# Hybrid decoder layer on one core: constant matmuls, the gate sums, the x1 term and the last scatter moved

### Which function is being tuned?

```python
sc = silu(c)
mod = sc @ w_ada + b_ada              # shift_a, scale_a, gate_a, shift_f, scale_f, gate_f
h = rmsnorm(x, g_attn) * (1 + scale_a) + shift_a
proj = h @ w_in + b_in                # q, k, v of 8 MoBA heads; q of 8 window heads, 2 kv heads
o = concat(moba(...), sliding_window(...))
x = x + gate_a * (o @ w_out + b_out)  # x1 in the kernel
h = rmsnorm(x, g_ffn) * (1 + scale_f) + shift_f
for e in range(32):                   # combine: softmax over the 4 best of the router
    y = (clip(u) + 1) * (g * sigmoid(1.702 * g)) @ w_down[e] + b_down[e]
    out = out + combine[:, e:e + 1] * y
x = x + gate_f * out
return rmsnorm(x, g_final)
```

### What was edited?

There are four parts.

1. The constant matmuls between the halves of strips 2 and 3 go. One group of four now stands ahead of strip 0, one ahead of the transposes of x, and the group behind `mod_total(3)` has eight instead of four.
2. `gate_total` moves into the gate products of the first expert, in front of the second half of their second chunk. ScalarE copies each total to SBUF, and GpSimd adds the bias row and multiplies b_down. VectorE has a new wait in front of `take_y`.
3. `begin_totals` adds b_down's part alone. x1 is added in the last pass, one of four tiles in each expert, behind its gate products.
4. The last expert's scatter of column half 0 stood in the middle of its second down chunk. It now stands behind all of its products.

```diff
@@ gpsimd
+            pool.wait_ge(same_in, 16 * 6)
+            for i in (10, 11):
+                pool.wait_ge(gate_copied, i - 9)
+                g = gates[:, 1, (i % 2) * CW:(i % 2 + 1) * CW]
+                pool.tensor_tensor(g, gate_strips[i % 2], g, ALU.add).then_inc(ada_taken, 1)
+            pool.wait_ge(ada_taken, 4)
+            pool.wait_ge(bdown_in, 16)
+            pool.tensor_tensor(bdown_sb, bdown_sb, gates[0:NE, 1, :], ALU.mult).then_inc(bdown_ready, 1)
@@ scalar
             last.then_inc(xT_act, 1)
+            for i in (10, 11):
+                a.wait_ge(mod_sums, i - 5)
+                a.activation(gate_strips[i % 2], gate_bank[i][:, :], ACT.Copy).then_inc(gate_copied, 1)
             a.wait_ge(comb_turned, 1)
@@ vector, experts
+                    v.wait_ge(ada_taken, 4)
                     wait_experts(v, it, e, 5)
@@ vector, ahead of the loops
-            for i in (10, 11):
-                v.wait_ge(mod_sums, i - 5)
-                g = gates[:, 1, (i % 2) * CW:(i % 2 + 1) * CW]
-                v.tensor_tensor(g, gate_bank[i][:, :], g, ALU.add).then_inc(ada_taken, 1)
             v.wait_ge(routed, 1)
-            v.wait_ge(ada_taken, 4)
-            v.wait_ge(bdown_in, 16)
-            v.tensor_tensor(bdown_sb, bdown_sb, gates[0:NE, 1, :], ALU.mult).then_inc(bdown_ready, 1)
@@ tensor, mod_strips
                     if k % HT == 0:
-                        if i >= 2:
-                            keep_clock(2 if k else 1, bank[7])
                         wait_half(pe, n, k // HT)
@@ tensor, head
             pe.wait_ge(sc_ready, 1)
+            pe.wait_ge(consts, 5)
+            keep_clock(1, bank[6])
             mod_strips(0)
-            pe.wait_ge(consts, 5)
             pe.wait_ge(line_copied, 1)
+            keep_clock(1, bank[7])
...
             mod_total(3)
-            keep_clock(1, bank[7])
+            keep_clock(2, bank[7])
@@ tensor, products
+                        if totals and c == 1 and k == HT:
+                            gate_total(10)
+                            gate_total(11)
@@ tensor, begin_totals
-                        pe.matmul(total[t][c][:, :], ident[:, :], x_rows[:, t, cols], start=False, stop=False)
+
+            def add_x1(t, c):
+
+                cols = slice(c * CW, (c + 1) * CW)
+                pe.matmul(total[t][c][:, :], ident[:, :], x_rows[:, t, cols], start=False, stop=False)
@@ tensor, experts
-                        gate_total(10)
-                        gate_total(11)
+                    if closing:
+                        add_x1(*divmod(e, 2))
...
-                            if ending and c == 1 and k == HT:
-                                pe.wait_ge(y_first, it * EPB + EPB)
-                                pe.wait_ge(gT_ready, it * 2 + 2)
-                                scatter((0,), True)
@@ tensor, end
+            pe.wait_ge(y_first, bodies * EPB)
+            pe.wait_ge(gT_ready, bodies * 2)
+            scatter((0,), True)
             pe.wait_ge(y_ready, bodies * EPB)
             scatter((1,), True)
```

More of the change, by code:

```diff
@@ L199, in build @@
         mod_ready, ada_rows, ada_taken = sem("mod_ready"), sem("ada_rows"), sem("ada_taken")
-        gate_strips_taken = sem("gate_strips_taken")
+        gate_strips_taken, gate_copied = sem("gate_strips_taken"), sem("gate_copied")
         strips_taken, mod_sums = sem("strips_taken"), sem("mod_sums")
@@ L1243, in turn_act, with products @@
                 last.then_inc(act_turned, 1)
-            def products(e, it, g, banks, second_half):
+            def products(e, it, g, banks, second_half, totals=False):
                 odd = e % 2
@@ L1296, in experts @@
                     second_half = (xT_act, 1) if opening and e == 0 else (xT_ready, half_of_xT + 1)
-                    products(e, it, 0, (G, G), None if odd else second_half)
+                    products(e, it, 0, (G, G), None if odd else second_half, opening and e == 0)
                     if opening and e == 0:
```

### What does the profiler show before the change?

The page is one execution under the profiler, slowest core; times in us unless marked ns, Lnnn a source line. Parts: engine busy times, 40 slices in busy tenths (PEclk is TensorE's granted clock), DMA queues, the critical chain, the costliest instruction groups (busy, mean ns, idle before and its releaser), DMA issues.

```text
span 1109.5 us, 19579 instructions
## 1 busy us (share of the span) xinstructions
PE 1030.0 (93%) x8228; PEld 681.6 (61%) x8228; DVE 336.1 (30%) x941; ACT 117.8 (11%) x279; POOL 1.4 (0%) x12
## 2 busy tenths in 40 slices
PE   5999998999999999998989898977999998989897
PEld 2768545667666666665656565644666665656564
DVE  1564835313131313131313131310313221313132
ACT  2112632000100010001000000000000000000002
POOL 0000000000000000000000000000000000000000
PEclk9999999999999999999999999997999999999999
DMA  9999839999999999999999999999999999999994
GB/s 375 401 422 396 353 114 376 425 427 387 426 427 427 427 429 428 428 429 429 428 429 429 428 429 429 428 424 425 428 427 426 429 428 428 429 426 426 428 425 170
DMA packets 39835, 450.61 MB, mean 406 GB/s; under 512 B 5558, under 2 KB 8296, under 8 KB 10344
## 3 DMA queue, kind: packets, MB, share of 16 engines
q1 hardware_dynamic: 38672, 447.56, 95.9%
q10 hardware_dynamic: 1112, 2.31, 0.6%
HBM read 448.39 MB, written 1.47 MB: 405 GB/s over the span
## 4 chain that ended last, share of the span: by engine, by line
PE 61%; DMA 35%; DVE 2%; issue 2%; ACT 0%; SPq 0%; DVEq 0%
DMA ring<-w_experts 34%; PE bank L1265 24%; PE bank L1348 13%; PE bank L1230 5%; PE bank L987 4%; PE bank L1107 2%; PE bank L1221 2%; PE bank L1242 1%; PE bank L1036 1%; DMA ring<-w_head 1%; PE bank L941 1%; PE bank L1261 1%; PE bank L928 1%; PE bank L1316 1%; PE bank L1050 0%
## 5 line engine op out<-in xcount | busy, mean ns | idle before, releaser
L1265 PE MATMUL bank<-ring,late 128*64 128x256 f32 x4096 | 483.2, 383 | 43.4 <-DMA ring<-w_experts 28.3
L1265 PEld LDWEIGHTS bank<-ring,late 128*64 128x64 f32 x4096 | 289.3, 137 | 192.4 <-issue 38.6
L1348 PE MATMUL bank<-ring,late 128*64 128x256 f32 x2048 | 240.2, 383 | 9.4 <-DMA ring<-w_experts 9.4
L1348 PEld LDWEIGHTS bank<-ring,late 128*64 128x64 f32 x2048 | 142.9, 137 | 93.3 <-issue 16.1
L822 DVE TENSOR_TENSOR late<-bank,gates 64x256 f32<-64x256 f32 x128 | 54.0, 422 | 166.3 <-PE bank L1348 165.4
L842 DVE TENSOR_SCALAR late<-bank 128x256 f32<-128x256 f32 x64 | 27.2, 425 | 236.0 <-PE bank L1265 236.0
L835 DVE TENSOR_SCALAR late<-bank 128x512 f32<-128x512 f32 x32 | 22.1, 691 | 217.8 <-PE bank L1265 217.8
L514 ACT ACTIVATE late<-late 128x512 f32<-128x512 f32 x32 | 20.1, 630 | 520.3 <-DVE late L835 520.3
L1221 PEld LDWEIGHTS bank<-late,x_rows 128*128 128x128 f32 x544 | 62.0, 192 | 7.0 <-issue 6.2
L1221 PE MATMUL bank<-late,x_rows 128*128 128x128 f32 x544 | 65.3, 278 | 0.0
L1230 PE MATMUL bank<-late 128*128 128x256 f32 x256 | 59.7, 386 | 1.0 <-DVE late L822 1.0
(11 more groups left out here) (178 smaller groups left out, 435.5 us busy)
## 6 DMA issues: line engine op xcount, KB each, us to landing
ring<-w_experts SPq DMA_DIRECT2D x190, 2048.0 KB, 32.2
ring<-w_head SPq DMA_DIRECT2D x36, 1024.0 KB, 19.9
ring<-w_experts SPq DMA_DIRECT2D x4, 1024.0 KB, 32.9
late<-bias_lines SPq DMA_DIRECT2D x1, 2048.0 KB, 33.8
x_rows<-x SPq DMA_DIRECT2D x2, 512.0 KB, 4.7
gates<-b_ada_row SPq DMA_DIRECT2D x2, 512.0 KB, 20.2
ring<-w_kv SPq DMA_DIRECT2D x2, 512.0 KB, 17.1
out<-late SPq DMA_DIRECT2D x4, 256.0 KB, 2.1
```

What stands on the lines that cost most here:

```text
L1265: last = pe.matmul(to[half * SLOTS:(half + 1) * SLOTS, c * QW:(c + 1) * QW], xT_e[:, e // 2 % 2, k, odd * SLOTS:(odd + 1) * SLOTS], ring[: ...
L1348: last = pe.matmul(to[rows * SLOTS:(rows + 1) * SLOTS, :], actT[:, blk * P + part * SLOTS:blk * P + (part + 1) * SLOTS], ring[:, n % RING, ...
```

### How fast was the old version?

| what | value |
|---|---|
| median of 3 runs | 1108.42 us (1106.94 to 1109.55) |
| the profiled execution | 1111.27 us |
| its span, first to last instruction | 1109.5 us |
| outside its span | 1.8 us |
| TensorE busy | 1030.0 us, 93% of the span |
| VectorE busy | 336.1 us, 30% |
| ScalarE busy | 117.8 us, 11% |
| GpSimd busy | 1.4 us, 12 instructions |
| moved by DMA | 450.61 MB, 406 GB/s over the span |

### What did the forecast say?

Weight loads were taken to bound the kernel, TensorE's savings counting only where they advance loads or shorten the tail. 6.4 + 2.0 + 2.7 + 0.95 = 12.05 us off the 1108.4 us median gave 1096.4 us, range 1093.0 to 1101.5.

### What happened to the run time?

Change in run time: -0.84%.

The changed kernel took 1099.26 us (median of 4, 1098.57 to 1100.32) against 1108.56 us (median of 4, 1106.94 to 1109.55) of the kernel before: ratio 0.9916, 95% interval 0.9902 to 0.9930, so 9.3 us less (7.8 to 10.9). The forecast was 12.0 us less and 1096.4 us, with 1093.0 to 1101.5 as its range: direction and range hold, and the gain is 2.7 us smaller. The profiled executions are 1111.27 us before and 1098.57 us after. That is 12.7 us, nearly the forecast's sum, and part of what has to be explained is why this pair agrees with it and the medians do not.

The account below looks back on a forecast made before the run.

Parts of the forecast that it names:

- the term of 6.4 us: Head, part 1: moving the constant matmuls out of the strips saves 6.4 us, all of it passing through to the load stream.
- both its bounds, 5.2 and 7.0: Part 1: 5.2 us from removed matmuls at the trace's clock; at most 7.0 before TensorE's first w_kv product meets w_kv's landing.
- up to 3.6 us, of which it counted 1.2: Head: the new groups close idle gaps, so the clock rises earlier and the transposes, first total and strip 1 run faster.
- clock falls back: Rival, head strips: without constant matmuls the clock drops, the projection starts 1.8 us later, 1104.6 us in all; chance 0.06.
- Predicted 2.3 us earlier: Opening expert, part 2: TensorE's transposes of G start 2.3 us earlier, since gate totals sit inside the products and sums leave VectorE.
- 1.4 us against 2.0: Part 2: 2.0 us of load time regained from 188 to 211 us, bounds 0 and 2.6, the lower covering a later slot release.
- 1.6 and not 2.7 us in the time: Part 3: x1 leaving begin_totals lets a load out earlier, regaining all 2.7 us lost from 250 to 262 us; bounds 0 and 2.7.
- "Cost nothing" in the last pass: Last pass, part 3: the moved x1 matmuls hide in TensorE's waits for weights; small margin, 1 us the price without it.
- where 0.95 was predicted: Kernel end, part 4: the column-0 scatter fills TensorE's idle before the column-1 scatter, saving 0.95 us, bounds 0.4 and 1.0.
- A low clock through the whole projection: Rival, Q projection: the lower clock holds throughout, doubling its 14.05 us of work, 10.2 us slower, 1118.6 us; chance 0.04.
- The stream's idle times: Rival, load stream: its idle times don't shrink, parts 2 and 3 give 0 to 1 us, 1100.5 us; partial case 0.19.
- VectorE's ada steps: Rival, head: VectorE's ada steps bind before the first w_kv product; if stream idle stayed too, 1107 to 1109 us; chance 0.05.

Follow-up runs that it names:

- a_noearly: The changed kernel without the two new groups of constant matmuls ahead of strip 0 and of the transposes: 1099.76 us, ratio 0.9922 to the kernel before.
- p2_gate: The kernel before with part 2 alone (gate totals inside the products, sums on GpSimd): 1106.96 us, ratio 0.9987.
- p3_x1: The kernel before with part 3 alone (x1 added in the last pass): 1107.16 us, ratio 0.9986.
- p4_scatter: The kernel before with part 4 alone (last scatter behind all products): 1107.87 us, ratio 0.9992.
- after2: The changed kernel run and profiled once more with no line changed: 1100.50 us, ratio 0.9922 to the kernel before.
- a_kvfirst: The changed kernel with the bias-line load split so that w_kv goes ahead of its second half: 1098.46 us, ratio 0.9905 to the kernel before.
- b_all: The changed kernel with the edits of a_kvfirst, a_totback and a_x1early together: 1099.67 us, ratio 0.9907 to the kernel before.
- p1_kv: The kernel before with part 1 and with w_kv loaded ahead of the second half of the bias lines: 1105.74 us, ratio 0.9965.
- p1_head: The kernel before with part 1 alone (constant matmuls of the head moved): 1105.94 us, ratio 0.9969.
- a_totback: The changed kernel with the gate totals again behind the first expert's gate products, sums kept on GpSimd: 1099.75 us, ratio 0.9918 to the kernel before.
- a_x1early: The changed kernel with the four x1 products in the last pass's first two experts, none in the last two: 1099.65 us, ratio 0.9917 to the kernel before.
- b_keep3: b_all plus one group of four constant matmuls between the halves of strip 3: 1097.77 us, ratio 0.9893 to the kernel before.

### Why the prediction came out as it did

**Part 1: the edits did what was said, the size was wrong.** This is the step that failed: the term of 6.4 us, with both its bounds, 5.2 and 7.0; measured were 3.4 us (2.0 to 4.8). It was worked out from one execution of the kernel before, with its late rise of the clock. The upper bound was 102.96 - 96.0 and comes to some 3 to 4 us in the traces with an early rise. Three other traces with the same head have w_kv's first user at 98.75, 99.12 and 100.43 instead of 102.96. The end point was right: with the changed strips and the old order of loads the user stands between 95.98 and 98.19 in six traces (a_noearly among them), and in three of them TensorE waited there for w_kv until about 96.2. The means are 99.4 for the three and 96.8 for the six, 2.7 us apart, and alone the part measured 3.4. The prediction took the late rise for the kernel's own and the earlier one for a gain of the new groups, up to 3.6 us, of which it counted 1.2. But three of four executions of the old head rose early without them, and there is then nothing to gain. Of the 6.4 us, then, some 3 hang on a state of the clock in the one profile, which most of the other traces don't have. How many of the timed executions had it is not known; with before's own trace in it the mean of the old head is 100.3, and 3.5 us above 96.8. Whether the new groups make a late rise rarer stays open (none of nine against two of five). The profiled pair shows 102.96 - 96.56 = 6.4 us to the digit, but by a late rise in before and a fall of the clock in after; so the projection's start at 35.26, where 35.2 was forecast, is luck. One pair of traces would have confirmed a wrong reason.

The same holds for the sum. The prediction noticed that the profiled execution stood 2.85 us above the median and subtracted the full 12.05 from the median. The late clock was probably part of that excess. Had its 3 us been taken out, the forecast would have been near 1099.4. This is argued and not shown: the profiled executions of p2_gate, p3_x1 and p4_scatter, with the early rise, were 1.7, 3.3 and 3.1 us below their medians, so they are no typical ones either.

**The rival "clock falls back" came true in part.** In after, after2, a_kvfirst and b_all the granted clock fell to 0.50 at about 28 us, inside strip 3, behind idle times of 0.8 us for VectorE's copy and, in after2, a_kvfirst and b_all, of 0.5 to 0.7 us for the strip's second half, and in p1_kv at 30.5. It put w_kv's user at 98.4 us at the latest, 2.2 us behind the landing of the old order near 96.2, and does not cost the 8.2 of the rival (1104.6 against 1096.4): it came once and late, in strip 3, and with the old order w_kv's landing would have stopped TensorE anyway. In the traces of p1_head, a_totback, a_x1early and a_noearly, with the same strips, it did not fall there. In the first three TensorE waited 1.8 to 2.2 us for w_kv instead, and the clock then stood at 0.50 for 3.4 us behind that wait. The Trainium skill, TensorE: Matmul & The Clock Gate, section "A second HAM failure mode: psum-queue depth-cycling", says that short idles between groups of matmuls can make the clock swing. This case's traces agree in part: the clock fell once in the head's strips in five of nine executions, with 0.50 granted from 28.0 to 34.8 us in after, and in four it did not. It also fell in p2_gate, which has the old strips with their constant matmuls (37.6 to 41.0 us). Why one execution falls and the next does not is open.

**Part 2: right on TensorE, smaller in the loads.** Predicted 2.3 us earlier, found 2.0; the sums took 1.25 us each against the upper end of 2.3 that was taken, and hid as said. Alone the part measured 1.4 us against 2.0. The prediction priced the later release of the second chunk's slot by a lower bound and did not name the load that pays. In after, load 29's gap of 2.0 us is gone, but load 28, which goes into that slot, is now issued 3.8 us before its predecessor lands instead of 5.2 and loses 1.4 us. Both together lost 2.0, 1.4 and 2.3 us in the traces of before, p3_x1 and p4_scatter, and 0.8 to 2.5 us in the six with part 2 as it is, so little is won there; with the totals behind the products it is 0.1, 0.4 and 1.6 (a_totback, b_keep3, b_all). What the prediction did not see at all is that the idle time of 2.79 us which it removes can have a second price, the clock behind it. p1_head and p1_kv pay it, and after, without the idle, does not. Why it came in these two and not in before, p3_x1 and p4_scatter, with the same 2.79 us, is open; that the shorter head brings it is a guess from two traces. It would make the whole larger than the sum of its parts, 9.3 against 7.3 us. The traces show this loss in the stretch; the medians cannot confirm it, for the sum of four parts is uncertain by 3.2 us (the root of their squared half intervals, 1.4, 1.7, 1.1 and 2.1).

**Part 3: right in the stretch, 1.6 and not 2.7 us in the time.** Load 41 lost 2.8 us before (2.6 in p4_scatter) and nothing in after or p3_x1; 333 GB/s became 427. But in p2_gate, without part 3, it lost nothing either: there it was issued 4.1 us ahead of its predecessor's landing instead of 1.4. The terms of parts 2 and 3 overlap, which the prediction, adding lead to lead, did not use. And the 2.7 us was again one execution's: loads 41 and 42 together lost 2.8, 1.5, 0.2, 2.7 and 2.5 us in the five traces without part 3 (before, p1_head, p2_gate, p4_scatter, p1_kv), 1.9 in the mean, and at most 0.6 in the nine with it. "Cost nothing" in the last pass was not quite so: the margin was used up, and TensorE came 0.3 us late in after (0.5 in p3_x1, by the time from the last landing to the end). The cover was one execution's as well: before had two waits there, of 1.20 and 1.04 us, the first because load 206 had lost 1.4 us, while p4_scatter, whose load 206 lost nothing, has one of 1.01, and two products take 2.1 us. The difference of 1.1 us lies inside the interval of 0.4 to 2.7.

**Part 4: right in the trace.** TensorE had the weights and the idle time was filled, and the tail shrank by 1.4 us where 0.95 was predicted. The 0.9 us of the medians agrees but could as well be nothing (a loss of 1.2 to a gain of 3.0).

**The rivals of the other side.** A low clock through the whole projection was seen in no execution. Of the falls in the strips and the projection none lasted past 41.0 us, and the projection's first 64 records go on to about 49. The stream's idle times did shrink, and VectorE's ada steps did not bind: the idle at w_kv's first user was for w_kv.

**What stays open.** The profiled pair differs by 12.7 us: 6.9 up to the landing of load 32 (215.4 to 208.5), 2.8 at load 41, 1.1 after the last landing, and 1.9 elsewhere. Every trace has single gaps of 0.3 to 1.7 us behind load 44, 4.9 to 6.4 us in all, and nothing here says what they are. They change from one trace to the next, but not freely: in the same six of the fourteen traces load 206 lost 0.8 to 1.4 us and load 157 or 158 lost 0.6 to 1.6 (before, p1_head, p2_gate, a_kvfirst, a_totback, p1_kv). Whether a GpSimd that works disturbs a load was not tried by itself; in a_totback it works from 179.3 to 184.2 us, and loads 27 and 28, which land at 183.4 and 188.2, lost 0.5 us and nothing. Nor is it known why b_all did not gain more from three edits that each removed a wait or a gap.

### What carries over to other kernels?

Before a term is worked out from rows that depend on the clock, look whether the execution is typical: its excess over the median may be the very term. The same holds for a gap of one load: look at a second trace before it is counted as a gain or as cover. An edit that saves time ahead of a load is worth only what the load's landing leaves, and an idle time left behind it may cost a fall of the clock besides, as in p1_head. When a slot's release is moved, name the load that goes into it and how long before the landing of its predecessor it will be issued, for a gap that is closed at one load easily opens at its neighbour.

### What did the runs show of the hardware?

- The same instructions in the same order saw the clock rise at 13.7 to 14.7 us in three executions and at 25.2 in one; 16 transposes took 1.94 or 3.65 us.
- The clock stood at 0.50 for 3.4 us behind single idle times of 1.8 to 2.8 us (p1_head twice, a_totback, a_x1early, p1_kv), in stretches that kept TensorE busy on either side. The same idle of 2.79 us left it at 1.00 in before, p3_x1 and p4_scatter.
- It fell without any idle too. With x1 gone from begin_totals, eight records of b_down's product, which has 32 rows, stand together for 3.8 us; behind or at the end of them the clock fell for 3.4 us in five of the nine traces with part 3 (p3_x1 at 236.0 us, where the scatter behind took 5.21 us instead of 3.7; a_noearly, a_x1early, b_all, b_keep3) and in none of the five without it. It cost TensorE some 1.6 us where load 41, the next to wait for it, was issued at least 5.6 us ahead, so the time does not show it.
- A 2 MB load issued late before its predecessor's landing tended to lose time: load 28 nothing at 5.2 us ahead (before), 1.4 at 3.8 (after), 2.4 at 3.1 (a_x1early), and load 41 2.8 at 1.4 (before). It is no fixed bound: at 3.3 us ahead load 28 lost 0.1 in after2, and load 26, 5.9 ahead, 0.7 in after.
- GpSimd's add of two 128x512 float32 tiles took 1.25 us against VectorE's 0.69 of the same sum, 1.8 times. The Trainium skill, GPSIMD Engine Reference, section "3.1 Elementwise — side-by-side cycle accounting", gives 1.96 times for a longer one; the trace agrees roughly, with 1.8.
